# Attention scores from two half-height products side by side, with q and k split into high and low parts where they are transposed

## The diff under test

q and k are split into high and low parts straight from the PSUM bank of their transposes: ScalarE writes the high part, VectorE the low part, both for 128 partitions (two heads) at once. The stacks are gone, with their ScalarE and VectorE work per block of queries. VectorE's split of q is new work in slots 6 to 9, and the transposes of the next tile wait for it. The scores of a step are six products over 64 partitions each instead of four over 128; the two heads of the pair, on partitions 0 to 63 and 64 to 127, take turns.

```diff
--- before.py
+++ after.py
@@ -139,14 +139,6 @@
     return min(STEPS, GROUPS - 2 + m - ATT0)
 
 
-def block_split_at(slot):
-
-    if slot == ATT0 - 3:
-        return 0
-    s = slot + 1 - ATT0
-    return s // PAIRS if 0 < s < STEPS and s % PAIRS == 0 else None
-
-
 def rounds_at(slot):
 
     done = 0
@@ -183,13 +175,12 @@
         w_lo = sb("w_lo", [P, RING, KQ * CW], F32R)
 
 
-        with nc.sbuf_tensor("k_stack", [P, HEADS, SEQ], F32R) as k_stack:
-            pass
+        with nc.sbuf_tensor("k_split", [P, 2, PAIRS, SEQ], F32R) as k_split:
+            k_hi, k_lo = k_split[:, 0, :, :], k_split[:, 1, :, :]
         x_h = sb("x_h", [P, MT, D_MODEL])
         x_rows, h_out = x_h, x_h
-        qT = sb("qT", [P, PAIRS, SEQ])
-        q_hl = sb("q_hl", [P, HEADS, P], F32R)
-        q_lh = sb("q_lh", [P, HEADS, P], F32R)
+        q_hi = sb("q_hi", [P, PAIRS, SEQ], F32R)
+        q_lo = sb("q_lo", [P, PAIRS, SEQ], F32R)
 
 
         with nc.sbuf_tensor("idx_stack", [P, IDX_HEADS + 2, SEQ], F32R) as idx_stack:
@@ -263,8 +254,8 @@
         idx_lo_done, idx_mm, relu_done, score_step, round_step, mask_done = sems(
             "idx_lo_done idx_mm relu_done score_step round_step mask_done")
 
-        klo_done, q_hi_done, q_lo_done, qk_done, max_done, negmax_done, exp_done = sems(
-            "klo_done q_hi_done q_lo_done qk_done max_done negmax_done exp_done")
+        klo_done, qlo_done, qk_done, max_done, negmax_done, exp_done = sems(
+            "klo_done qlo_done qk_done max_done negmax_done exp_done")
         pt_done, pt_evac, pv_done, att_step, y_att_psum, att_mixed = sems(
             "pt_done pt_evac pv_done att_step y_att_psum att_mixed")
 
@@ -429,6 +420,8 @@
                 pe.wait_ge(rope_done, i + 1)
                 pe.wait_ge(t_evac, i)
                 pe.wait_ge(idx_lo_done, MT)
+                if MT < i <= 2 * MT:
+                    pe.wait_ge(qlo_done, i - MT)
                 if 2 * MT < i <= 3 * MT:
                     pe.wait_ge(klo_done, i - 2 * MT)
                 for j in range(4):
@@ -485,15 +478,18 @@
 
                 b, p = s // PAIRS, s % PAIRS
                 pe.wait_ge(klo_done, MT)
-                pe.wait_ge(q_lo_done, b + 1)
-                for hh in range(2):
-                    if s == 0:
-                        pe.wait_ge(relu_done, IDX_HEADS * (MT - 1))
-                    else:
-                        pe.wait_ge(max_done, 2 * s + hh - 1)
-                    h, o = 2 * p + hh, score_ps[hh][:, 0:cols(b)]
-                    pe.matmul(o, q_hl[:, h, :], k_stack[:, h, 0:cols(b)], start=True, stop=False)
-                    pe.matmul(o, q_lh[:, h, :], k_stack[:, h, 0:cols(b)], start=False, stop=True).then_inc(qk_done, 1)
+                pe.wait_ge(qlo_done, MT)
+                if s == 0:
+                    pe.wait_ge(relu_done, IDX_HEADS * (MT - 1))
+                else:
+                    pe.wait_ge(max_done, 2 * s)
+                t = slice(b * P, (b + 1) * P)
+                for i, (q, k) in enumerate(((q_hi, k_hi), (q_hi, k_lo), (q_lo, k_hi))):
+                    for hh in range(2):
+                        r = slice(64 * hh, 64 * hh + 64)
+                        mm = pe.matmul(score_ps[hh][:, 0:cols(b)], q[r, p, t], k[r, p, 0:cols(b)], start=i == 0, stop=i == 2)
+                        if i == 2:
+                            mm.then_inc(qk_done, 1)
 
             def ret_scores(n):
 
@@ -673,16 +669,10 @@
                             "p (a t) -> p a t", a=2), ACT.Copy)
                     act.activation(idx_kh[:, t], ps[:, 2 * P:3 * P], ACT.Copy).then_inc(t_evac, 1)
                     return
-                if c == 2:
-                    for hh in range(2):
-                        ins = act.activation(k_stack[0:64, hh::2, t], mid_ps[64 * hh:64 * hh + 64, :].rearrange(
-                            "p (a t) -> p a t", a=PAIRS), ACT.Copy)
-                    ins.then_inc(t_evac, 1)
-                    return
                 if i == 3 * MT:
                     act.wait_ge(idx_mm, IDX_HEADS * (MT - 1))
                 src = mid_ps[:, :].rearrange("p (a t) -> p a t", a=4)
-                dst = {1: qT, C_RQK: retT[:, 0:4, :]}[c][:, :, t]
+                dst = {1: q_hi, 2: k_hi, C_RQK: retT[:, 0:4, :]}[c][:, :, t]
                 act.activation(dst, src, ACT.Copy).then_inc(t_evac, 1)
 
             def relus(b):
@@ -692,15 +682,6 @@
                     if b >= 2:
                         act.wait_ge(score_step, 5 * (b - 2) + h + 1)
                     act.activation(work[:, h, 0:cols(b)], idx_ps[h][:, 0:cols(b)], ACT.Relu).then_inc(relu_done, 1)
-
-            def block_q_hi(b):
-
-                if b:
-                    act.wait_ge(qk_done, HEADS * b)
-                for dst, r in ((q_hl, 0), (q_lh, 64)):
-                    for hh in range(2):
-                        ins = act.activation(dst[r:r + 64, hh::2, :], qT[64 * hh:64 * hh + 64, :, b * P:(b + 1) * P], ACT.Copy)
-                ins.then_inc(q_hi_done, 1)
 
             def exps(s):
                 b, p = s // PAIRS, s % PAIRS
@@ -771,8 +752,6 @@
                     exps(g - ATT0)
                 if RET0 <= g < RET0 + 2 * MT and (g - RET0) % 2 == 1:
                     ret_squares((g - RET0) // 2)
-                if block_split_at(g) is not None:
-                    block_q_hi(block_split_at(g))
                 if g >= GROUPS:
                     i = g - GROUPS
                     act.wait_ge(h_added, i + 1)
@@ -988,24 +967,19 @@
                 dve.tensor_tensor(idx_kl[:, t], ps[:, 2 * P:3 * P], idx_kh[:, t].bitcast(F32),
                                   ALU.subtract).then_inc(idx_lo_done, 1)
 
+            def query_lo(m):
+
+                t = slice(m * P, (m + 1) * P)
+                dve.wait_ge(t_evac, MT + m + 1)
+                dve.tensor_tensor(q_lo[:, :, t], mid_ps[:, :].rearrange("p (a t) -> p a t", a=PAIRS),
+                                  q_hi[:, :, t].bitcast(F32), ALU.subtract).then_inc(qlo_done, 1)
+
             def key_lo(m):
 
                 t = slice(m * P, (m + 1) * P)
                 dve.wait_ge(t_evac, 2 * MT + m + 1)
-                for hh in range(2):
-                    ins = dve.tensor_tensor(k_stack[64:128, hh::2, t], mid_ps[64 * hh:64 * hh + 64, :].rearrange(
-                        "p (a t) -> p a t", a=PAIRS), k_stack[0:64, hh::2, t].bitcast(F32), ALU.subtract)
-                ins.then_inc(klo_done, 1)
-
-            def block_q_lo(b):
-
-                dve.wait_ge(q_hi_done, b + 1)
-                for dst, r in ((q_hl, 64), (q_lh, 0)):
-                    for hh in range(2):
-                        upper = (q_hl[0:64, 0::2, :], q_lh[64:128, 1::2, :])[hh]
-                        ins = dve.tensor_tensor(dst[r:r + 64, hh::2, :], qT[64 * hh:64 * hh + 64, :, b * P:(b + 1) * P],
-                                                upper.bitcast(F32), ALU.subtract)
-                ins.then_inc(q_lo_done, 1)
+                dve.tensor_tensor(k_lo[:, :, t], mid_ps[:, :].rearrange("p (a t) -> p a t", a=PAIRS),
+                                  k_hi[:, :, t].bitcast(F32), ALU.subtract).then_inc(klo_done, 1)
 
             def index_scores(b):
 
@@ -1176,6 +1150,8 @@
                 if g == MT:
                     for m in range(MT):
                         index_lo(m)
+                if 0 <= g - 2 - MT < MT:
+                    query_lo(g - 2 - MT)
                 if 0 <= g - 2 - 2 * MT < MT:
                     key_lo(g - 2 - 2 * MT)
                 if g >= RET0 + 1 and (g - RET0) % 2 == 1 and (g - RET0) // 2 < MT - 1:
@@ -1200,8 +1176,6 @@
                     masked_max(g - ATT0)
                 if RET0 <= g < RET0 + 2 * MT and (g - RET0) % 2 == 1:
                     retention_out((g - RET0) // 2)
-                if block_split_at(g) is not None:
-                    block_q_lo(block_split_at(g))
                 for r in rounds_at(g):
                     topk_round(r)
```

## What the kernel has to compute

```python
SEQ, D_MODEL, ATT_HEADS, ATT_HEAD_DIM, Q_BLOCK = 512, 1024, 8, 64, 128
u = rms_norm(h, norm_gain[layer])
z = jnp.einsum('bsd,de->bse', u, w_in[layer])
(q_a, k_a, v_a, g_a, q_i, k_i, w_i, q_r, k_r, v_r, g_r) = jnp.split(z, split_points, axis=-1)
q_a = rotary(q_a.reshape(B, S, ATT_HEADS, ATT_HEAD_DIM), pos, ATT_ROPE_DIM, ROPE_THETA)
k_a = rotary(k_a.reshape(B, S, ATT_HEADS, ATT_HEAD_DIM), pos, ATT_ROPE_DIM, ROPE_THETA)
...
# for each block of 128 queries
score = jnp.einsum('bqh,bqhs->bqs', wb * (IDX_HEADS ** -0.5), jax.nn.relu(logits))
score = jnp.where(causal[None], score, -jnp.inf)
_, sel = lax.top_k(score, topk)             # topk = 128
...
att = jnp.einsum('bqhd,bqkhd->bhqk', qb, kg) * (hd ** -0.5)
att = jnp.where(valid[:, None], att, -jnp.inf)
p = jax.nn.softmax(att, axis=-1)
out = jnp.einsum('bhqk,bqkhd->bqhd', p, vg)
```

## Baseline

| what | value |
|---|---|
| median of three runs | 296.0 us |
| the profiled execution's own time | 295.84 us |
| its span in the trace | 293.7 us |
| tensor engine, matmuls busy | 281.2 us (96%), 1504 instructions |
| tensor engine, weight loads busy | 240.7 us (82%) |
| VectorE busy | 201.4 us (69%) |
| ScalarE busy | 143.1 us (49%) |
| GpSimd busy | 68.6 us (23%) |
| chain that ended last | tensor engine 75%, VectorE 12%, DMA 5%, issue 3% |

### Its profile

How to read it: one execution, slowest core, us unless ns; L and a number is a source line. 1 busy time by engine, 2 the same in 40 slices (tenths; PEclk the granted TensorE clock), 3 DMA queues, 4 the chain that set the end, 5 groups by cost and what they waited for, 6 DMA issues and landing times.

```text
span 293.7 us, 4386 instructions
## 1 busy us (share of the span) xinstructions
PE 281.2 (96%) x1504; PEld 240.7 (82%) x1504; DVE 201.4 (69%) x410; ACT 143.1 (49%) x305; POOL 68.6 (23%) x121
## 2 busy tenths in 40 slices
PE   5998999999999999997999999999999999999991
PEld 5996888888878888886888888788888988888891
DVE  1865799999999997759984863629646634854341
ACT  4766946333544533571666444564534662350231
POOL 1027322335200049990400203022010020000211
PEclk9799999999999999999999999999999999999998
DMA  7997520422332072040404220130210407311123
GB/s 227 405 342 280 169 76 0 143 73 74 98 116 75 0 208 78 2 143 1 135 11 143 72 73 0 33 112 7 77 63 0 137 8 230 129 36 36 74 86 128
DMA packets 15092, 30.09 MB, mean 102 GB/s; under 512 B 1376, under 2 KB 2912, under 8 KB 15072
## 3 DMA queue, kind: packets, MB, share of 16 engines
q1 hardware_dynamic: 14064, 28.71, 30.3%
q10 hardware_dynamic: 1008, 1.12, 1.1%
HBM read 27.73 MB, written 2.10 MB: 102 GB/s over the span
## 4 chain that ended last, share of the span: by engine, by line
PE 75%; DVE 12%; DMA 5%; issue 3%; POOL 2%; ACT 1%; ACTq 0%; SPq 0%; POOLq 0%; DVEq 0%
PE bank L417 19%; PE bank L419 18%; PE bank L418 18%; PE bank L467 6%; DVE keys L1035 3%; PE bank L481 3%; DVE top L1033 3%; DMA x_h<-in_x 3%; DVE w_lo L947 2%; DMA w_raw<-in_w_in 2%; PE bank L495 2%; PE bank L496 2%; DVE k_stack L996 1%; PE bank L505 1%; PE bank L526 1%
## 5 line engine op out<-in xcount | busy, mean ns | idle before, releaser
L417 PE MATMUL bank<-w_hi,xT_hi 128*128 128x512 f32 (+1 forms) x296 | 116.6, 394 | 0.3 <-ACT v_att L643 0.3
L419 PE MATMUL bank<-w_hi,xT_lo 128*128 128x512 f32 (+1 forms) x296 | 114.0, 385 | 0.0
L418 PE MATMUL bank<-w_lo,xT_hi 128*128 128x512 f32 (+1 forms) x296 | 113.8, 385 | 0.0
L419 PEld LDWEIGHTS bank<-w_hi,xT_lo 128*128 128x128 f32 x296 | 55.6, 188 | 11.4
L417 PEld LDWEIGHTS bank<-w_hi,xT_hi 128*128 128x128 f32 x296 | 55.7, 188 | 10.9 <-ACT v_att L643 0.6
L418 PEld LDWEIGHTS bank<-w_lo,xT_hi 128*128 128x128 f32 x296 | 55.8, 189 | 9.9
L947 DVE TENSOR_TENSOR w_lo<-w_raw,w_hi 128x1024 fp32r<-128x1024 f32 (+1 forms) x39 | 46.9, 1217 | 17.1 <-ACT w_hi L597 16.8
L597 ACT ACTIVATE w_hi<-w_raw 128x1024 fp32r<-128x1024 f32 (+1 forms) x39 | 39.7, 1029 | 7.9 <-DMA w_raw<-in_w_in 4.5
L712 ACT ACTIVATE work<-work,small 128x128 f32<-128x128 f32 (+3 forms) x32 | 17.7, 556 | 34.0 <-DVE small L1058 34.0
L882 POOL TENSOR_TENSOR th<-zt,tab 128x64 f32<-128x64 f32 (+1 forms) x24 | 14.5, 605 | 59.3 <-ACT zt L647 59.1
L1033 DVE MAX8 top<-keys 128x8 f32<-128x256 f32 (+2 forms) x48 | 26.9, 560 | 1.3
(11 more groups left out here) (122 smaller groups left out, 378.0 us busy)
## 6 DMA issues: line engine op xcount, KB each, us to landing
w_raw<-in_w_in SPq DMA_DIRECT2D x28, 512.0 KB, 3.8
w_raw<-in_w_out SPq DMA_DIRECT2D x8, 512.0 KB, 3.7
x_h<-in_x SPq DMA_DIRECT2D x4, 512.0 KB, 8.3
retT<-in_x SPq DMA_DIRECT2D x8, 256.0 KB, 3.6
mix<-in_x_cols SPq DMA_DIRECT2D x3, 512.0 KB, 7.8
out<-x_h SPq DMA_DIRECT2D x4, 320.0 KB, 2.5
w_raw<-in_w_in SPq DMA_DIRECT2D x3, 324.0 KB, 7.0
out<-x_h ACTq DMA_DIRECT2D x4, 192.0 KB, 2.7
```

Of the source, the lines that this page charges most:

```text
L417: pe.matmul(o, xh, hi[:, kk, c0:c0 + w], start=first, stop=False)
L418: pe.matmul(o, xh, lo[:, kk, c0:c0 + w], start=False, stop=False)
L419: mm = pe.matmul(o, xl, hi[:, kk, c0:c0 + w], start=False, stop=last)
```

## Expected

The prediction took the tensor engine as the bound: -2.5 us (paired products) + 4.8 (shape changes) - 1.7 (old q wait) + 1.9 (new q wait) = +2.5 us, so 298.5 us; range 292.5 to 303.0 us.

## Measured

Run time went up by 0.82%.

The changed kernel takes 298.35 us (median of six runs, 298.18 to 298.85), the kernel before 295.75 us in the same comparison. The ratio is 1.0082, 95% interval 1.0057 to 1.0106: slower by 0.8%, within the 1% that the prediction called its second likeliest case, and 0.15 us from its 298.5 us. The sum came out right, in part by luck: the price of changing the array's shape was 1.3 us too small, and differences of 1.2 us that it didn't forecast made up for that.

A forecast was written before the change was run, and what follows sets the result against it.

The forecast's parts named there:

- second likeliest case: The whole kernel's time within 1% of the kernel before; chance 0.41, against 0.44 slower and 0.15 faster by over 1%.
- The tensor engine bounds the kernel: Matmuls busy for 96% of the span; VectorE and ScalarE work counts only where the tensor engine waits for it.
- Six half-height products as three overlapping pairs: Scores of 16 steps: four full-height products, about 10.1 us in all, become three pairs taking 7.6 us: -2.5 us.
- The basis of the forecast: At retention's product, 64 columns of weights, the visit takes 0.68 us extra for 0.42 us of loads, which overlap.
- Changing the array's shape and back: At each attention step's scores, the array changes to halves and back, priced at 0.3 us a visit: +4.8 us.
- The old wait for the q split: Before block 1's first scores, the 1.72 us of waiting is for the q split that goes: -1.7 us.
- A new wait: In slot 8, the fourth q tile's transposes must wait for VectorE's split of the third: +1.9 us.
- The clock times on the way: VectorE's slot 8 work begins 1.4 us later than 60.60 us; third q tile's split ends near 63.9 us.

## Afterwards

### Why the prediction was right in its sum, and where its terms were off

The main cause of the slowdown is the form of the scores: six half-height products per step instead of four full-height ones cost 3.55 us, measured by the changed kernel with only its scores put back to four full-height products (294.8 us against 298.35 us). That is more than the whole loss of 2.6 us. What is behind it is the change of the array's shape, twice in each of 16 steps: one small half-height product per step, added to the kernel before and nothing else, took it from 295.86 to 302.07 us, about 0.34 us for each change and back beside the product. In the changed kernel a change and back comes to 0.34 us where the score products have 128 columns and to about 0.40 us where they have more, 6.1 us in 16 steps, and the halves' overlap gives back 2.5 us of that.

**The tensor engine bounds the kernel: right.** The change took 12.2 us of busy time off VectorE and 11.5 us off ScalarE and the kernel became slower. VectorE's work counted only where the tensor engine waited for it, in the two waits below.

**Six half-height products as three overlapping pairs, each at the price of one full-height product, -2.5 us: right.** With all six products moved to one half the kernel takes 306.38 us, 8.0 us more than with two halves. At 512 columns the six then take 1.59 instead of 0.91 us, three products of 0.23 us more, and over all 16 steps the start times give 7.5 us for the three products more per step. A pair therefore costs what a single product costs, and three pairs in place of four products save one product per step, 0.11 to 0.23 us, 2.5 us in all. The basis of the forecast was thinner than that: retention's product with 64 columns of weights, where eight weight loads took 0.42 us.

**Changing the array's shape and back, 0.3 us a step, +4.8 us: right in kind, too small by 1.3 us.** This is the term that was mis-sized. The start times of single products give it, now that the pairs have a price: with 512 columns, 1.45 us pass from the start of the last full-height product before the six (204.20 us) to the second one after them (205.65 us), where the same work without a change of shape would take 0.11 + 3 x 0.23 + 0.23 = 1.03 us. That is 0.42 us for this step; the steps with 256 columns or more come to 0.39 to 0.42 us, those with 128 columns to 0.34 us, as much as the single small product measured alone. Why the longer visits cost 0.06 us more isn't shown. Together with the overlap the scores were forecast at +2.3 us and cost +3.6 us, by step 0.24, 0.28, 0.20 and 0.18 us in the blocks with 128, 256, 384 and 512 columns: least where the one product saved is longest. The Trainium skill, page "TensorEngine Tiling (Array Packing)", section "Key Properties", says "Changing tiling mode (not just tile) drains the TensorE"; it gives no time for it. These traces agree: the weight loader idles 0.17 to 0.35 us before the half-height products and up to 0.37 us behind them.

**The old wait for the q split before the first scores of the second block goes, -1.7 us: right.** In the kernel before the tensor engine stood 1.72 us there. Where the wait was, the start times fall by 1.93 us in the kernel with the new splits and the old scores.

**A new wait, since VectorE's split of q comes late among its top-k rounds, +1.9 us: right.** The tensor engine waits 1.67 us for the third q tile's split before it transposes the fourth tile, and its start times fall back by 1.84 us there. With two top-k rounds moved out of VectorE's slot before, the wait is gone and the kernel takes 296.63 us, 1.7 us less. The clock times on the way were off: VectorE began the weight split before it at 61.01 us, 0.4 us later than in the kernel before and not 1.4, and ended the q split at 62.82 us instead of 63.9; but the tensor engine was ahead by 0.66 us too, so the distance came out as forecast.

**What the sum left out: about -1.2 us.** In the two traces the changed kernel leads by 0.66 us at the start of slot 5 (a slot is one tile's 24 projection products, some 5.5 us). It gains 0.54 us more in slots 12 and 13, where the kernel before has a wait of 0.2 us for VectorE's split of k, which the change makes in one operation instead of two. The second can't be laid to the change: the kernel before with one half-height product added per step still has the old splits, and it gains 0.55 us there too. Nor is the first shown to belong to it: at the first product of slot 4 the traces of all six other kernels lead that of the kernel before, by 0.04 to 0.76 us, also the one with the old splits (0.68 us, which is gone again by slot 5, where it lags by 0.37 us). So the total was met in part by luck, because a term too small by 1.3 us and unforecast differences of 1.2 us cancel: 3.6 - 1.9 + 1.8 - 1.2 = +2.3, against the 2.45 us between the last products and the 2.6 us between the medians.

### What to carry to other kernels

Half-height products save the tensor engine's time only if a visit to them saves more than its change of shape costs: here 0.34 to 0.42 us from full height and back, up to nearly two full-height products of 512 columns. Each visit of this kernel saved one product, so even the best case, with 512 columns, still lost 0.18 us. By these numbers a visit would have to save two products of 512 columns to come out just ahead; that is an estimate, no run shows it. Count what a regrouping does to the number of visits before counting the overlap. And when work leaves an engine that isn't the bound, look at the slots in which the bound waits for it: a split of 0.68 us put among VectorE's top-k rounds cost 1.8 us, and moving two of these rounds to the end of the selection got 1.7 us back.

### What the runs showed of the hardware that was not expected

The order in the program of products on different halves didn't matter: with three products of one half listed ahead of three of the other, they still ran in pairs. The products with the low part of q, third and sixth in the program, came last (four with the high part from 204.58 us, two with the low part at 205.16 us), the six took 0.91 us as before, and the kernel 298.18 against 298.35 us. The Trainium skill, page "TensorE: Matmul & The Clock Gate", section "The mechanism", has matmuls start and end in program order and only weight loads go ahead; the records of this run show matmuls of one half passing those of the other, so here the measurement goes against it for products on different halves, unless the order was changed before the products reached the engine, which the profile doesn't show.

A product over 64 partitions costs the same as one over 128: six on one half with 512 columns took 1.59 us, 1.38 us at 0.23 us each and the rest for the change of shape. Two on different halves take no longer than one.
